# Choosing the last tile's experts ahead of the decode tokens', bank by bank, in a decoder step of two layers

### What does this kernel compute?

```python
q = (xb @ w_q).reshape(blk, PEER_HEADS, 2, PEER_KDIM // 2)
s = jnp.einsum('thcd,hcnd->thcn', q, sub_keys)
s1, i1 = lax.top_k(s[:, :, 0], PEER_TOPK)
s2, i2 = lax.top_k(s[:, :, 1], PEER_TOPK)
cand = (s1[..., :, None] + s2[..., None, :]).reshape(blk, PEER_HEADS, PEER_TOPK * PEER_TOPK)
sc, ci = lax.top_k(cand, PEER_TOPK)
...
eidx = e1 * N_KEYS + e2
g = jax.nn.softmax(sc, axis=-1)
act = jax.nn.gelu(jnp.einsum('td,thkd->thk', xb, u_tab[eidx]))
coef = g * act
return jnp.einsum('thk,thkd->td', coef, v_tab[eidx])
```

### Which lines change?

The last tile's scores are made beside its queries, one bank of four score rows after another, and VectorE ranks each bank as it comes, ahead of the decode tokens. TensorE makes the queries of tile 0 before it waits for the decode choice. The decode rows' dots and weights are put between the ranking steps of tile 0, the sum of their rows between those of tile 1. The scores of tile 1 come in the middle of the queries of tile 2. Three table chunks instead of five come ahead of the one-hots, and two more between them. `EARLY` goes from 64 to 72, and two small stores of ScalarE move behind the attention stage.

```diff
@@ -167,7 +167,7 @@
-EARLY = DEC // 2 * NG
+EARLY = (DEC + 1) // 2 * NG + NG // 2
...
@@ -451,6 +451,7 @@
+    first_scores_ready = sem("first_scores_ready")
...
@@ -660,7 +661,7 @@
-            pool.wait_ge(chosen, l * (TILES + 2) + 2)
+            pool.wait_ge(chosen, l * (TILES + 2) + 3)
...
@@ -890,8 +891,8 @@
-            def queries(t):
-                for g in range(HC // 4):
+            def queries(t, groups=range(HC // 4)):
+                for g in groups:
...
@@ -902,6 +903,7 @@
+                copied = []
...
@@ -910,10 +912,14 @@
-            def scores(slot, got):
+                    copied.append(na[0])
+                    if h % 2 and h > 1:
+                        scores(0, copied[h - 2], (h // 2 - 1,))
+                scores(0, copied[PH - 1], (PH // 2 - 1,))
+            def scores(slot, got, groups=range(HC // 4)):
...
-                for g in range(HC // 4):
+                for g in groups:
...
@@ -952,23 +958,19 @@
-            got = na[0]
-            pe.wait_ge(act_bank_free, got)
...
-            scores(0, got)
-            pe.wait_ge(chosen, l * (TILES + 2) + 1)
+            q0 = queries(0)
+            pe.wait_ge(chosen, l * (TILES + 2) + 2)
...
-            q0 = queries(0)
...
@@ -976,7 +978,9 @@
-            q2 = queries(2)
+            queries(2, (0, 1))
+            scores(0, q1)
+            q2 = queries(2, (2, 3))
...
@@ -990,15 +994,14 @@
-            scores(0, q1)
-            ahead(5)
+            ahead(3)
...
-                if n % 4:
+                if n % 4 or n < 8:
...
@@ -1188,9 +1191,6 @@
-        act.wait_ge(state_landed, 32)
-        act.dma_start(outs["rgp"], xp[:, :, SEQ:SEQ + RGC - 1]).then_inc(outputs_stored, 16)
-        act.dma_start(outs["rgs"], xd[:, :, :, 1:RGC]).then_inc(outputs_stored, 16)
...
@@ -1223,7 +1223,7 @@
-            act.wait_ge(outputs_stored, 16 * 6)
+            act.wait_ge(outputs_stored, 16 * 4)
...
@@ -1248,6 +1248,9 @@
+        act.wait_ge(state_landed, 32)
+        act.dma_start(outs["rgp"], xp[:, :, SEQ:SEQ + RGC - 1]).then_inc(outputs_stored, 16)
+        act.dma_start(outs["rgs"], xd[:, :, :, 1:RGC]).then_inc(outputs_stored, 16)
...
@@ -1260,8 +1263,8 @@
-            def queries(slot):
-                for g in range(HC // 4):
+            def queries(slot, groups=range(HC // 4)):
+                for g in groups:
...
@@ -1271,11 +1274,20 @@
+                    if h % 2 and h > 1:
+                        first_scores(h // 2 - 1)
+                first_scores(PH // 2 - 1)
+                act.sem_inc(scores_ready, 1)
+            def first_scores(g):
+                b = take()
+                act.copy(sc[:, 4 * g:4 * g + 4, :], b[:, :].rearrange("p (a c) -> p a c", a=4)).then_inc(act_bank_free, 1)
+                act.wait_ge(act_bank_free, na[0])
+                act.sem_inc(first_scores_ready, 1)
...
-                if turns:
-                    act.wait_ge(scores_used, l * TILES + turns)
+                act.wait_ge(scores_used, l * TILES + turns)
...
@@ -1315,8 +1327,8 @@
-            scores(0)
-            exps(0, DP, 1)
+            exps(0, P, PH)
+            exps(1, DP, 1)
...
@@ -1324,20 +1336,20 @@
-            exps(1, P, PH)
...
+            queries(1, (0, 1))
+            scores(2)
...
-            queries(1)
-            scores(2)
...
-            ahead(5)
+            queries(1, (2, 3))
+            ahead(3)
...
-                if n % 4:
+                if n % 4 or n < 8:
...
@@ -1613,7 +1625,7 @@
-                dve.wait_ge(outputs_stored, 16 * 6)
+                dve.wait_ge(outputs_stored, 16 * 4)
...
@@ -1675,7 +1687,7 @@
-        def choose(r, nh, sc, wait_places, beside=()):
+        def choose(r, nh, sc, wait_places, beside=(), parts=None):
...
@@ -1703,7 +1715,12 @@
-            top16(2 * nh, lambda i: sc[0:r, i, :], lambda i: v16[0:r, i, :], lambda i: i16[0:r, i, :])
+            for part in range(parts[0] if parts else 1):
+                first = part * 4
+                if parts:
+                    parts[1](part)
+                top16(4 if parts else 2 * nh, lambda i: sc[0:r, first + i, :], lambda i: v16[0:r, first + i, :],
+                      lambda i: i16[0:r, first + i, :])
...
@@ -1819,10 +1836,28 @@
+            def tile(turns, beside=()):
+                step.clear()
+                if turns:
+                    dve.wait_ge(scores_ready, l * (TILES + 1) + turns + 1)
+                choose(P, PH, sc, lambda: dve.wait_ge(indices_turned, 1 + l * DT + (turns > 2) + (turns > 3)), beside,
+                       None if turns else (HC // 4, lambda g: dve.wait_ge(first_scores_ready, l * HC // 4 + g + 1)))
+                dve.wait_ge(top_exps_ready, l * (TILES + 1) + turns + 1)
+                gates(P, PH, coef.rearrange("p (h k) -> p h k", h=PH))
+            def keep(t):
+                step(dve.tensor_copy(gt[:, t, :], coef))
+                step(dve.tensor_copy(eix[:, t, :], e2f[:, 0, :]))
+            tile(0)
+            keep(1)
+            dve.sem_inc(chosen, 1)
...
-            dve.wait_ge(scores_ready, l * (TILES + 1) + 1)
+            dve.wait_ge(scores_ready, l * (TILES + 1) + 2)
...
-            dve.wait_ge(top_exps_ready, l * (TILES + 1) + 1)
+            dve.wait_ge(top_exps_ready, l * (TILES + 1) + 2)
...
@@ -1831,40 +1866,36 @@
-            def tile(turns, beside=()):
-                step.clear()
-                dve.wait_ge(scores_ready, l * (TILES + 1) + turns + 1)
-                choose(P, PH, sc, lambda: dve.wait_ge(indices_turned, 1 + l * DT + (turns > 2) + (turns > 3)), beside)
-                dve.wait_ge(top_exps_ready, l * (TILES + 1) + turns + 1)
-                gates(P, PH, coef.rearrange("p (h k) -> p h k", h=PH))
-            def keep(t):
-                step(dve.tensor_copy(gt[:, t, :], coef))
-                step(dve.tensor_copy(eix[:, t, :], e2f[:, 0, :]))
-            tile(1)
-            keep(1)
+            def row_dot(k):
+                def work():
+                    if k == 0:
+                        dve.wait_ge(dec_rows_spread, l + 1)
+                    dve.wait_ge(rows_landed[k], 16 * (l * (GROUPS // 2) + 1))
+                    step(dve.tensor_tensor_reduce(ring[k], ring[k], xrep, 1.0, 0.0, ALU.mult, ALU.add, ddot[:, k:k + 1]))
+                    dve.sem_inc(rows_free, 1)
+                    if k == DK - 1:
+                        dve.sem_inc(dots_ready, 1)
+                return work
+            def row_weights():
+                dve.wait_ge(act_results, HEADS + l * (GT + 1) + 1)
+                step(dve.tensor_tensor(dcf, ddot, dex[:, DK:2 * DK], ALU.mult))
+                step(dve.tensor_tensor(dw, small[:, 32:32 + DEC].unsqueeze(1).broadcast_to([P, DK, DEC]),
+                                       dcf.unsqueeze(2).broadcast_to([P, DK, DEC]), ALU.mult))
+                dve.sem_inc(dec_coefs_ready, 1)
+            def later():
+                pass
+            tile(2, [later] * 4 + [row_dot(k) for k in range(DK)] + [later, row_weights])
...
-            dve.wait_ge(dec_rows_spread, l + 1)
-            for k in range(DK):
-                dve.wait_ge(rows_landed[k], 16 * (l * (GROUPS // 2) + 1))
-                step(dve.tensor_tensor_reduce(ring[k], ring[k], xrep, 1.0, 0.0, ALU.mult, ALU.add, ddot[:, k:k + 1]))
-                dve.sem_inc(rows_free, 1)
-            dve.sem_inc(dots_ready, 1)
-            dve.wait_ge(act_results, HEADS + l * (GT + 1) + 1)
-            step(dve.tensor_tensor(dcf, ddot, dex[:, DK:2 * DK], ALU.mult))
-            step(dve.tensor_tensor(dw, small[:, 32:32 + DEC].unsqueeze(1).broadcast_to([P, DK, DEC]),
-                                   dcf.unsqueeze(2).broadcast_to([P, DK, DEC]), ALU.mult))
-            dve.sem_inc(dec_coefs_ready, 1)
-            tile(2)
-            dve.sem_inc(chosen, 1)
-            for c in range(2):
-                b = take()
-                x = xs[0:DEC, TILES, c * 512:(c + 1) * 512]
-                dve.tensor_tensor(x, x, b[0:DEC, :], ALU.add).then_inc(dve_bank_free, 1)
-            dve.wait_ge(dve_bank_free, nv[0])
+            def add_rows():
+                for c in range(2):
+                    b = take()
+                    x = xs[0:DEC, TILES, c * 512:(c + 1) * 512]
+                    dve.tensor_tensor(x, x, b[0:DEC, :], ALU.add).then_inc(dve_bank_free, 1)
+                dve.wait_ge(dve_bank_free, nv[0])
...
@@ -1878,7 +1909,8 @@
-            tile(3, [group(n, n == 0) for n in range(half)])
+            groups = [group(n, n == 0) for n in range(half)]
+            tile(3, groups[:2] + [add_rows] + groups[2:])
...
```

### What does the profiler show before the change?

The page is one execution under the profiler, slowest core; times in us unless marked ns, Lnnn a source line. Parts: engine busy times, 40 slices in busy tenths (PEclk is TensorE's granted clock), DMA queues, the critical chain, the costliest instruction groups (busy, mean ns, idle before and its releaser), DMA issues.

```text
span 3563.4 us, 56872 instructions
## 1 busy us (share of the span) xinstructions
PE 3171.9 (89%) x17422; PEld 2037.1 (57%) x17422; DVE 2640.2 (74%) x5828; ACT 402.2 (11%) x954; POOL 1629.2 (46%) x1447
## 2 busy tenths in 40 slices
PE   6968888999877799999999899898777999999997
PEld 3452123487753466666655685696633666666654
DVE  5957675266999888888877421387999888988777
ACT  1111212011210000000000100112200100000000
POOL 2726662011027756676666100011067666666664
PEclk9989998999889999999999999999889999999999
DMA  5878885213249999999999516224289999999998
GB/s 190 305 161 312 307 311 185 113 57 127 83 176 404 387 407 410 408 408 410 409 410 410 194 71 48 114 106 125 90 326 401 409 410 410 398 410 409 410 410 338
DMA packets 299980, 1021.62 MB, mean 287 GB/s; under 512 B 57805, under 2 KB 59253, under 8 KB 296638
## 3 DMA queue, kind: packets, MB, share of 16 engines
q0 software_dynamic: 188928, 687.95, 50.6%
q1 hardware_dynamic: 84928, 324.07, 23.8%
q10 hardware_dynamic: 25982, 7.72, 2.3%
HBM read 1013.90 MB, written 5.72 MB: 286 GB/s over the span
## 4 chain that ended last, share of the span: by engine, by line
PE 45%; DMA 21%; DVE 16%; issue 13%; POOL 3%; ACT 1%; DVEq 1%; POOLq 0%; SPq 0%; ACTq 0%; PEldq 0%
PE ps L735 7%; DMA hn<-peer_v_in,area 7%; PE ps L747 6%; PE ps L1024 6%; PE ps L1015 5%; PE ps L898 5%; DMA hn<-peer_u_in,area 5%; DMA area<-peer_v_in,area 4%; PE ps L816 4%; PE ps L949 3%; DMA area<-peer_u_in,area 3%; DVE area L1921 2%; PE ps L910 2%; PE ps L937 2%; POOL area L641 1%
## 5 line engine op out<-in xcount | busy, mean ns | idle before, releaser
L641 POOL DMA_INDIRECT area<-peer_u_in,area x396 | 497.2, 1256 | 906.9 <-issue 275.2
L1024 PE MATMUL ps<-area 128*128 128x512 f32 x1600 | 744.3, 608 | 32.9 <-DVE area L1909 32.7
L1015 PE MATMUL ps<-hT,area 128*128 128x256 f32 x3200 | 723.3, 379 | 0.0
L1015 PEld LDWEIGHTS ps<-hT,area 128*128 128x128 f32 x3200 | 608.0, 190 | 168.0 <-issue 95.7
L641 POOL DMA_INDIRECT area<-peer_v_in,area x396 | 441.8, 1116 | 368.9 <-DVE xs L1926 150.7
L1024 PEld LDWEIGHTS ps<-area 128*128 128x128 f32 x1600 | 295.2, 193 | 339.9 <-issue 337.8
L1921 DVE CUSTOM_DVE_ANT_0 area<-area,hn 128x1024 f32<-128x1024 f32 x384 | 454.9, 1225 | 24.9 <-DMA area<-peer_u_in,area 19.0
L937 PE MATMUL ps<-area 128*128 128x32 bf16 x6144 | 192.3, 177 | 137.8 <-DVE area L1812 126.7
L937 PEld LDWEIGHTS ps<-area 128*128 128x128 bf16 x6144 | 185.6, 97 | 211.5 <-issue 187.5
L1926 DVE SCALAR_TENSOR_TENSOR hn<-area,hn 128x1024 f32<-128x1024 f32 x192 | 246.0, 1281 | 47.9 <-DMA area<-peer_v_in,area 44.5
L1926 DVE SCALAR_TENSOR_TENSOR xs<-area,xs 128x1024 f32<-128x1024 f32 x192 | 246.3, 1283 | 40.4 <-DMA area<-peer_v_in,area 27.7
(11 more groups left out here) (269 smaller groups left out, 3646.2 us busy)
## 6 DMA issues: line engine op xcount, KB each, us to landing
area<-peer_v_in SPq DMA_DIRECT2D x256, 512.0 KB, 6.8
area<-peer_ut_in SPq DMA_DIRECT2D x200, 512.0 KB, 8.6
area<-wq_in SPq DMA_DIRECT2D x8, 2048.0 KB, 18.4
hn<-peer_ut_in SPq DMA_DIRECT2D x28, 512.0 KB, 3.5
gain<-peer_ut_in SPq DMA_DIRECT2D x28, 512.0 KB, 3.7
area<-w_in_c_in SPq DMA_DIRECT2D x6, 2048.0 KB, 7.5
area<-w_in_a_in SPq DMA_DIRECT2D x5, 2048.0 KB, 11.4
area<-peer_u_in,area POOLq DMA_INDIRECT x396, 9.1
```

What stands on the lines that cost most here:

```text
L641: pool.indirect_dma_start(ring[r], None, ins[what + str(l)], bass.IndirectOffsetOnAxis(ap=idx[:, i:i + 1], axis=0)).then_inc(rows_landed[r ...
L1015: m = pe.matmul(ps[c % 2][:, 0:DT * P], us[c][:, k, :], hT[:, k, 0:DT * P], start=(k == 0), stop=(k == KD - 1))
L1024: m = pe.matmul(ps[2 + 2 * t + h][:, :], cT[:, c % 2, t * P:(t + 1) * P], vs[c % 2][:, h * 512:(h + 1) * 512], start=False, stop=False, sk ...
```

### What were the times without the change?

| | before |
|---|---|
| median of 3 runs | 3564.24 us (3562.41 to 3567.32) |
| profiled execution, its own time | 3565.18 us |
| its span | 3563.4 us |
| mean granted TensorE clock | 0.953 |
| busy: TensorE, VectorE, ScalarE, GpSimd | 89%, 74%, 11%, 46% |
| chain that ended last: PE, DMA, DVE, issue | 45%, 21%, 16%, 13% |
| DMA over the span | 1021.62 MB, mean 287 GB/s |

### Did it help?

The kernel needs nearly the same time, 0.42% less.

| | before | after |
|---|---|---|
| median | 3564.24 us (7 runs, 3557.04 to 3571.10) | 3551.00 us (7 runs, 3542.61 to 3552.02) |
| ratio | | 0.9958, 95% interval 0.9944 to 0.9972 |
| profiled execution, span | 3563.4 us | 3548.5 us |
| busy PE, DVE, ACT, POOL | 3171.9, 2640.2, 402.2, 1629.2 us | 3173.8, 2641.9, 402.5, 1623.1 us |

The kernel became 0.42% faster by the ratio of the runs (15 us; the medians lie 13 us apart), by the same work in another order. The small net figure hides two large ones. The page's slices of the kernel after (VectorE's busy tenths, and GB/s) show where to look: the third slice now moves 265 GB/s where it moved 161.

The account below looks back on a forecast made before the run. The preparation's chain was taken to run mostly through TensorE, with VectorE only part of the attention ticks' chain. Preparation 4 us plus attention 5 us gave 9 us off 3564 us; predicted 3556 us, range 3544 to 3567 us.

Parts of the forecast that it names:

- 4 us from the mixer's preparation: Channel mixer's preparation, once per layer: filling TensorE's gap with the next queries saves 2 us a layer, 4 us in all.
- 3 us kept: Mixer preparation, when the next tiles' queries begin: about 3 of TensorE's eleven idle microseconds are saved.
- 2 us of later ranking: Mixer preparation, behind the last group: VectorE keeps about ten ranking steps more, costing about 2 us.
- The early keys: Layer 0 attention: eight more key blocks ahead spare the ticks 8 times about 2.3 us of VectorE; counted as 5 us.
- the slice of 89 us: Third slice, layer 0: VectorE half busy and only 161 GB/s moved, so the eight extra key blocks fit there.
- The gap of eleven microseconds: Mixer preparation: TensorE stood from 741.1 to 752.54 us, its next queries waiting for the decode tokens' ranking.
- VectorE's 13.21 us ahead of the decode weights: Mixer preparation: this idle time goes, but VectorE waits for the same weights inside the tile, near 840 us.
- The sum is the same: One-hot phase, paced by TensorE up to 938 us: two table chunks move from ahead of it into it, total unchanged.
- My strongest way to the slower side: Extra early keys and a decode choice at 790 us holding TensorE cost 6 us a layer: 3572 us; slower by over 0.2%: 0.11.

### Why was the prediction right in its number and wrong in its reasons?

The forecast was 3556 us with a range of 3544 to 3567 us, and 3551.0 us was measured, against 3564.2 us before. It was a sum of 4 us from the mixer's preparation and 5 us from the attention stage. The measured sum is 37 us won in attention and about 24 us lost in the preparation. Two errors of opposite sign met, and that the total lies in the range is luck. The sum was also loose in itself: the terms that I named for the preparation, 3 us kept and 2 us of later ranking, leave 1 us a layer and not the 2 us that I counted.

**Main cause of the measured gain: the attention stage.** With its two edits alone, the stores moved and eight more key blocks multiplied early, the kernel took 3524.8 us against 3561.7 us, 37 us less.

- *The two stores were left out of the sum; this step failed first.* The change moves two small stores behind the attention stage, and I gave them no price. They write the recurrence's last inputs, one of them as 4096 separate runs of three floats, the other as 512. Issued from 232 to 235 us, right ahead of the first gathers of the ticks (the rounds that mix keys, values and the prompt's attention), they made a gather take 23.6 us to land, where the median of that stretch is 6.4 us, with the DMA engines busy for 0.74 to 1.71 of the time and 2 to 109 GB/s moved. Moving both alone took 17 us off (3544.5 us); moving only the one of 4096 pieces cut VectorE's wait from 17.7 to 1.2 us and took the kernel to 3549.3 us against 3566.8 us. The Trainium skill, page "DMA: Bandwidth & Descriptors", section "Specifications", states that a transfer needs at least 512 B to run at line rate, as below this the engine does a read-modify-write. The trace agrees in the rate, with 2 to 109 GB/s in the stretch of the 12-byte runs; the read-modify-write itself no trace here shows. The same page of the Trainium skill, section "Queues, rings and completion order", states that an engine serves its queues in turn, a whole packet of descriptors at a time. No run here shows the packets; what the trace shows is that a gather issued by GpSimd was held up behind a store issued by ScalarE.
- *The early keys were mis-sized.* I gave eight key blocks fewer in the ticks 5 us; alone they won 15 us (3546.3 us against 3561.7 us). That there was room before the ticks was right: 131 GB/s were moved from 200 to 215 us before and 0 GB/s from 215 to 225 us, and 297 and 168 GB/s after. My evidence for it was in part another thing, though: the slice of 89 us with only 161 GB/s (178 to 267 us) also holds the stop behind the stores. I took VectorE for one of several bounds of the ticks, and so counted about a quarter of the 18 us (8 times 2.3) that it was spared; most of it came through.

**Main cause of what was lost: the decode tokens are chosen behind the last tile.** Chosen first again, they gave back 19 us of the 24 or 25 us.

- *The choice comes late, and more hangs on it than I saw.* TensorE's wait for the experts of the decode tokens was to be filled with the queries of the first tile; I put the choice at 73 us into the preparation and expected TensorE's next queries 3 us sooner. The spread of that choice began 77 us in (746.35 - 669.40) instead of 44.7 (751.51 - 706.81), and the next queries began 87.6 us in instead of 83.1, 4.5 us later. The gap of eleven microseconds that I read from the chain was only 6.6 us of idle time, as the last tile's scores lay in it; and it was not filled but grew to 11.0 us. ScalarE takes part in this: in its order the exponentials of both choices stand ahead of its copies of tile 0's queries, so it idled 14.14 and 18.84 us and copied them at 741.85 us, although TensorE had made them by then; and the scores of tile 0, which need nothing of the decode choice, stand behind its spread, so that VectorE stood 9.77 us before it could rank tile 0 (a wait that the chain does not pass through in this kernel). That was missed: I followed TensorE and VectorE only. With the decode tokens chosen first again, their spread in the middle of tile 0's queries and all else of the change kept, the time fell from 0.9958 to 0.9904 of the kernel before, 19 us, and the queries after tile 0's began 72.9 us in.
- *VectorE's 13.21 us ahead of the decode weights.* I said that it would be waited for inside the tile, and counted nothing for it. It was, for 10.36 us (at 805.70 us), and the chain runs through TensorE's queries there in both kernels, so nothing was saved.
- *The decode rows' sum behind the first one-hots was not priced.* TensorE waits for the buffers of this sum ahead of the first gates. TensorE stood 6.9 us ahead of them before and 10.0 us after, with this sum as the releaser; no run puts it back alone, so its price, some 3 us a layer, is read from the traces and not shown by a run.
- *"The sum is the same" for the chunks.* Right. Two of the table chunks that came ahead of the one-hots were put between them. From the first gate to the end of the last the phase took 48.8 us before (890.08 to 938.92) and 53.1 us after (854.95 to 908.00). With five chunks ahead again the turn behind it came at 929.98 us instead of 929.70 us and the kernel took 3549.2 us.
- *Two microseconds more of ranking behind the last group.* Right: from the end of the last gate to the turn 19.8 us before (938.92 to 958.72), 21.7 us after (908.00 to 929.70).

My strongest way to the slower side, a decode choice that holds TensorE, together with the extra early keys 6 us a layer, had the mechanism of the preparation, and the order of the choices cost more than that, 19 us over the two layers. (Twice 6 us onto 3564 us give 3576 us, where I wrote 3572 us.) The total came out faster only by the attention part, whose extra keys I had named there as a cost.

### What carries over to other kernels?

Give every line of a diff a price, the ones off to the side first: here two moved stores won 17 us, while the rewritten ranking lost 24 us. Look for small strided stores issued just ahead of gathers on which an engine waits; a high DMA share with few GB/s was their mark here, and a later place, behind the attention stage, gave back nothing of the gain that the runs show. When a long job is put ahead of a short one, list all that waits for the short one, on every engine and behind it in each engine's order: the ranking for eight tokens takes ten microseconds, and its scores, copied by 706.98 us, waited until 736.51 us for the ranking of the last tile; the next queries, the copies and the next tile's scores waited with it.

### What did the runs show of the hardware that was not expected?

- One store of 4096 runs of 12 bytes, 49 KB in all, held a gather for about 17 us (a landing of 23.6 us against a median of 6.4 in that stretch). An estimate from these numbers: 17 us for 256 pieces on each of 16 DMA engines, if they are spread evenly, are about 67 ns a piece. With the store of 512 pieces left in its place VectorE's wait was 1.16 us, and with both stores moved it had no wait there and one of 1.31 us further on, so that store cost it about a microsecond at most.
- A stop of TensorE is paid for again behind it. After the 11.00 us in which TensorE waited for the decode choice, its granted clock was 0.50 of full speed from 746.3 to 751.0 us, the lower of its two levels (1.2 GHz), and 1.00 from 757 us on. The repeated decode rows and the scores that follow took 3.71 and 5.89 us. With the decode tokens chosen first and no such stop ahead, the same work ran at a clock of 1.00 and took 1.98 and 3.84 us:

```profile
733.98 1.98 PE L978 MATMUL ps<-hn,rep 8*128 8x512 f32 x4
735.89 3.84 PE L925 MATMUL ps<-area 128*128 128x128 f32 x32
```

  So about 4 us of the 87.6 us until the next queries are the clock's. The kernel before paid in the same way, and less: behind its stop of 6.6 us the clock was at 0.50 from 751.5 to 757 us, and 256 matmuls of queries took 31.70 us, where they took twice 14.56 us with no stop ahead. The longer stop near 240 us in the kernel before shows hardly any such price of its own: the first eight matmuls of decode values behind it stand in the chain with 6.21 us, and with 6.02 us in the kernel after, where no wait ahead of them is longer than 4.91 us but the clock was at 0.50 from 235 to 245 us as well.
